# Norm transposes tile by tile, a modulation pair moved into the routing, first-layer loads issued by GpSimd

**Trace summary.** How to read it: one execution, slowest core, us unless ns; L and a number is a source line. 1 busy time by engine, 2 the same in 40 slices (tenths; PEclk the granted TensorE clock), 3 DMA queues, 4 the chain that set the end, 5 groups by cost and what they waited for, 6 DMA issues and landing times.

```text
span 1498.1 us, 31700 instructions
## 1 busy us (share of the span) xinstructions
PE 1218.3 (81%) x12850; PEld 666.9 (45%) x12851; DVE 578.4 (39%) x1305; ACT 208.6 (14%) x432; POOL 198.6 (13%) x348
## 2 busy tenths in 40 slices
PE   3999999879999999667996899978888765666664
PEld 1546454355555554333553775544444332333332
DVE  0192152257777777444776331541111101010102
ACT  3103310330000000000001332131000000000001
POOL 0004021011111111110110020112121101010100
PEclk9999999979999999999998899989999888888887
DMA  9531663598999979999999337787999999999995
GB/s 326 201 110 57 229 249 120 217 373 333 418 421 419 406 303 421 419 420 420 418 421 401 114 120 274 267 339 297 422 402 395 419 418 421 419 423 417 422 418 208
DMA packets 101562, 497.96 MB, mean 332 GB/s; under 512 B 10948, under 2 KB 13748, under 8 KB 85012
## 3 DMA queue, kind: packets, MB, share of 16 engines
q1 hardware_dynamic: 94004, 483.56, 80.2%
q0 software_dynamic: 4896, 7.98, 1.5%
q10 hardware_dynamic: 2624, 5.88, 1.0%
HBM read 498.73 MB, written 4.23 MB: 336 GB/s over the span
## 4 chain that ended last, share of the span: by engine, by line
PE 37%; SPq 18%; DMA 11%; DVE 5%; issue 4%; ACT 3%; DVEq 0%; POOL 0%; POOLq 0%
SPq L735 17%; PE bank L1456 13%; PE bank L1481 7%; PE bank L1471 5%; DMA work<-in_expert_w_out 4%; DMA ring<-in_expert_w_in 4%; PE bank L1205 3%; DVE resid L1578 2%; DMA states<-in_expert_w_in 2%; PE bank L1356 2%; ACT msb L937 2%; PE bank L1279 2%; PE bank L1462 2%; PE bank L1160 1%; PE bank L1179 1%
## 5 line engine op out<-in xcount | busy, mean ns | idle before, releaser
L1456 PE MATMUL bank<-ring,msb 128*32 128x256 f32 x3520 | 233.7, 410 | 81.8 <-DMA ring<-in_expert_w_in 62.9
L1578 DVE TENSOR_TENSOR resid<-bank,resid 128x512 f32<-128x512 f32 x384 | 238.0, 682 | 118.0 <-PE bank L1481 118.0
L937 ACT ACTIVATE msb<-bank 128x256 f32<-128x256 f32 (+1 forms) x194 | 70.4, 363 | 928.8 <-PE bank L1456 844.4
L1456 PEld LDWEIGHTS bank<-ring,msb 128*32 128x32 f32 x3520 | 112.2, 116 | 192.2 <-DMA ring<-in_expert_w_in 79.6
L1824 DVE COPY msb<-bank 128x256 f32<-128x256 f32 x87 | 36.5, 419 | 294.2 <-PE bank L1446 293.9
L1471 PE MATMUL bank<-ring,msb 128*32 128x256 f32 x1760 | 117.8, 412 | 38.8 <-DMA ring<-in_expert_w_out 30.4
L906 POOL COPY work<-work 128x256 f32<-128x256 f32 x88 | 34.9, 397 | 718.2 <-issue 356.4
L1205 PE MATMUL bank<-actT,ring 128*128 128x512 f32 (+1 forms) x384 | 124.3, 486 | 1.9 <-DMA ring<-in_w_in 1.9
L1481 PE MATMUL bank<-work 32*128 32x256 f32 x1408 | 105.5, 415 | 6.4 <-DVE msb L1843 4.6
L892 POOL DMA_INDIRECT work<-h_rows,gidx x88 | 90.1, 1024 | 75.0 <-POOL gidx L889 73.3
L1471 PEld LDWEIGHTS bank<-ring,msb 128*32 128x32 f32 x1760 | 58.6, 116 | 85.0 <-issue 40.0
(11 more groups left out here) (204 smaller groups left out, 1097.0 us busy)
## 6 DMA issues: line engine op xcount, KB each, us to landing
ring<-in_expert_w_in SPq DMA_DIRECT2D x84, 2048.0 KB, 27.9
ring<-in_expert_w_out SPq DMA_DIRECT2D x42, 2048.0 KB
ring<-in_w_mod SPq DMA_DIRECT2D x24, 2048.0 KB, 12.6
actT<-in_expert_w_in SPq DMA_DIRECT2D x22, 2048.0 KB
states<-in_expert_w_in SPq DMA_DIRECT2D x22, 2048.0 KB
work<-in_expert_w_out SPq DMA_DIRECT2D x22, 2048.0 KB
ring<-in_w_in SPq DMA_DIRECT2D x8, 2048.0 KB
ring<-in_w_out SPq DMA_DIRECT2D x4, 2048.0 KB
```

Of the source, the lines that this page charges most:

```text
L937: return act.activation(o, i, func, **kw)
L1456: ins = mm(PS[1][q, 0:256], xeT[:, c % 2, BLK * (c // 2):BLK * (c // 2 + 1)], w[:, k, 256 * g:256 * (g + 1)], start=c == 0, stop=c == KT - 1)
L1578: ins = tt(v, PS[4 + g].rearrange("p (t n) -> p t n", t=2), v, ALU.add)
```

**Timings so far.**

| | before |
|---|---|
| time, median of 3 (lowest to highest) | 1500.94 us (1500.25 to 1502.07) |
| profiled execution: its own time, its span | 1500.66 us, 1498.1 us |
| busy: TensorE, VectorE, ScalarE, GpSimd | 1218.3, 578.4, 208.6, 198.6 us |
| DMA | 497.96 MB, mean 332 GB/s |
| chain that ended last | PE 37%, SyncE's queue 18%, DMA 11%, DVE 5%, issue 4% |

**Reference program.**

```python
for l in range(2):
    sh1, sc1, ga1, sh2, sc2, ga2 = adaln(c, w_mod[l], b_mod[l])      # silu(c) @ w + b; the same for c_ctx
    cols = (rms_norm(x, g_norm1[l]) * (1 + sc1) + sh1) @ w_in[l]     # q, k, v, g, z, conv, short conv, pool
    y = concat([gla(cols), conformer(cols), short_conv(cols), pooling(cols)])
    x = x + ga1 * (y @ w_out[l])                                     # context tokens too, in the first layer
    m = rms_norm(x, g_norm2[l]) * (1 + sc2) + sh2
    x = x + ga2 * hier_moe(m, ...)      # top-1 of 4 groups, top-2 of its 8 experts, w_in 1024x1024, w_out 512x1024
return rms_norm(x, g_final)
```

**Change tried.** Norm: TensorE transposes a token tile as soon as it is scaled, over all eight channel blocks, where it worked block by block over all tiles. In the first norm of a layer VectorE does the scaling, after each reciprocal. For the second norm, the reciprocals of early tiles come earlier in VectorE's order. Modulation pair: the products `next` 2 and 3 and the transposes `nextT` 1 leave the end of the scan and go into the routing, with banks of their own; slots are dealt out and experts' chunks ordered accordingly. The transposes of the loop's first tokens go ahead of `tables`. The small vectors' transposes (`vec`) go behind the first input projections. A ScalarE square root on a dummy value follows the expert loop. The small loads of the first layer are issued by GpSimd instead of SyncE.

```diff
@@ -148,10 +148,7 @@
             steps += [("next", 0), ("next", 1)]
-    steps += [("out", last, 0), ("out", last, 1)]
-    if l + 1 < DEPTH:
-        steps += [("next", 2), ("next", 3), ("nextT", 1)]
-    return steps
+    return steps + [("out", last, 0), ("out", last, 1)]
@@ -183,9 +180,8 @@
             jobs += [(("mod", 2 * i), "A"), (("mod", 2 * i + 1), "A")] + turned_jobs("modT", i)
-    jobs += [(("vec",), "D")]
     jobs += [(("norm", 0, k), "AD"[k % 2]) for k in range(KT)]
-    jobs += [(("cgate", 0), "A"), (("ca", 0), "D"), (("cgate", 1), "A"), (("ca", 1), "D")]
+    jobs += [(("cgate", 0), "A"), (("ca", 0), "D"), (("cgate", 1), "A"), (("ca", 1), "D"), (("vec",), "D")]
     jobs += [(("scb", 0), "A"), (("scb", 1), "A"), (("scc", 0), "A"), (("scc", 1), "A")]
@@ -203,8 +199,15 @@
     jobs += [(("htok", t, h), "A") for t in range(nt) for h in range(2)]
-    jobs += [(("cnt",), "D"), (("pos",), "D"), (("blocks",), "D"), (("first", 0), ""), (("first", 1), ""), (("tables",), "D")]
+    more = l + 1 < DEPTH
+    jobs += [(("next", 2), "A")] * more + [(("cnt",), "D"), (("pos",), "D"), (("blocks",), "D")]
+    jobs += [(("next", 3), "A")] * more + [(("first", 0), ""), (("first", 1), "")]
+    jobs += (turned_jobs("nextT", 1) if more else []) + [(("tables",), "D")]
     return [((l,) + k, c) for k, c in jobs]
+BANK_OF = {("blocks",): 1, ("next", 3): 2, ("first", 0): 4, ("first", 1): 5, ("nextT", 1, 0): 6, ("nextT", 1, 1): 7,
+           ("tables",): 3}
@@ -231,7 +234,7 @@
             i = self.at[key]
-            b = min(held, key=held.get)
+            b = BANK_OF.get(key[1:], min(held, key=held.get))
             self.where[key], self.last[key] = b, held[b]
@@ -261,10 +264,8 @@
     slots = [0, 1, 2, 3] if l == 0 else []
-    slots += [0, 1, 2, 3, 0] + [1, 2, 1, 2, 3, 1] + [2, 1, 0, 3]
-    if l + 1 < DEPTH:
-        slots += [0, 3, 0, 3]
-    return slots
+    slots += [0, 1, 2, 3, 0] + [1, 2, 1, 2, 3, 1]
+    return slots + ([3, 1, 0, 2] + [0, 2, 0, 2] if l + 1 < DEPTH else [2, 1, 0, 3])
@@ -617,6 +618,9 @@
             ins.then_inc(s_oneh, 1)
+            if l + 1 < DEPTH:
+                shift_scale(l, 1, "nextT")
+            first_tokens()
@@ -654,7 +658,7 @@
                 nonlocal n
-                eng.dma_start(o, i).then_inc(s_par, 16)
+                eng.dma_start(o, i).then_inc(s_par[l], 16)
                 n += 1
@@ -716,13 +720,6 @@
                     sp.dma_start(slot_view(key), src).then_inc(slot_ready[s], 16)
-                    if l == 0 and local == 3:
-                        sp.wait_ge(s_setup, 4)
-                        load_params(sp, 0)
-                        sp.dma_start(cst[:, INV:], t_in["consts"][:, INV:]).then_inc(s_inv, 16)
-                        b = t_in["b_mod"][1].rearrange("(i p k) -> p i k", p=P, k=KT)
-                        sp.dma_start(bnext[:, :, :], b[:, 0:2, :]).then_inc(s_next, 16)
-                        sp.dma_start(gnext[:, :], t_in["g_norm1"][1].rearrange("(p k) -> p k", k=KT)).then_inc(s_next, 16)
@@ -734,10 +731,13 @@
-                early = ((0, 1), (0, 0)) if l + 1 < DEPTH else ((0, 0), (2, 0), (0, 1))
-                for e, c in early + ((0, 2),) + ((2, 0),) * (l + 1 < DEPTH) + ((2, 1), (2, 2), (1, 0), (1, 1), (1, 2)):
+                if l + 1 < DEPTH:
+                    ahead = (0, 1), (0, 0), (0, 2), (2, 1), (1, 0), (2, 0), (2, 2), (1, 1), (1, 2)
+                else:
+                    ahead = (0, 0), (2, 0), (0, 1), (0, 2), (2, 1), (2, 2), (1, 0), (1, 1), (1, 2)
+                for e, c in ahead:
                     s = expert_slot(e, c)
-                    if s in (0, 3):
+                    if s < 4:
                         key = [k for k in stream(l) if chunks.where[k][0] == s][-1]
@@ -827,6 +827,15 @@
                 pool.memset(S0, 0.0).then_inc(s_setup, 1)
+                if l == 0:
+                    s, landed = chunks.where[(0, "mod", 1)]
+                    pool.wait_ge(slot_ready[s], landed)
+                    pool.wait_ge(s_setup, 6)
+                    load_params(pool, 0)
+                    pool.dma_start(cst[:, INV:], t_in["consts"][:, INV:]).then_inc(s_inv, 16)
+                    b = t_in["b_mod"][1].rearrange("(i p k) -> p i k", p=P, k=KT)
+                    pool.dma_start(bnext[:, :, :], b[:, 0:2, :]).then_inc(s_next, 16)
+                    pool.dma_start(gnext[:, :], t_in["g_norm1"][1].rearrange("(p k) -> p k", k=KT)).then_inc(s_next, 16)
                 n = POOL_N if nt == TILES else POOL_X
@@ -894,7 +903,6 @@
-                pool.memset(ye[1], 0.0).then_inc(b_ye[l], 1)
                 got(pool, "D", l, "blocks")
@@ -906,7 +914,10 @@
                     pool.sem_inc(s_mark, 1)
-                    if isinstance(k, int):
+                    if isinstance(k, int) and k == 0:
+                        if l + 1 < DEPTH:
+                            pool.wait_ge(made, jobs.at[(l, "nextT", 1, 1)] + 1)
+                        pool.memset(ye[1], 0.0).then_inc(b_ye[l], 1)
                         pool.wait_ge(s_tab, l + 1)
@@ -956,19 +967,18 @@
                     act.wait_ge(s_gend, l)
-                scratch = xn[:, 0 if t == 1 else t, :]
+                scratch = xn[:, t, :] if n else work[:, 4096 + 1024 * (t % 2):5120 + 1024 * (t % 2)]
                 link(act.activation(scratch, X[:, t, :], ACT.Square, accum_out=ss[:, t:t + 1]))
...
-                for t in range(tiles + 1):
-                    if t < tiles:
-                        root_of_squares(l, n, t)
-                    if t >= 1 and l < DEPTH:
-                        act.wait_ge(s_rstd, norm_base(l, n) + t)
-                        act.activation(xn[:, t - 1, :], X[:, t - 1, :], ACT.Copy,
-                                       scale=rstd[:, t - 1:t]).then_inc(s_xn, 1)
+                for t in range(tiles):
+                    root_of_squares(l, n, t)
+                    if n == 1:
+                        act.wait_ge(s_rstd, norm_base(l, n) + t + 1)
+                        act.activation(xn[:, t, :], X[:, t, :], ACT.Copy,
+                                       scale=rstd[:, t:t + 1]).then_inc(s_xn, 1)
@@ -1077,13 +1087,10 @@
                           "next": lambda n: mod_rows(l, n, "next")}
-                late = [("next", 2), ("next", 3)]
                 for k in gla_steps(l):
-                    if k[0] in stages and k not in late:
+                    if k[0] in stages:
                         stages[k[0]](k[1])
                 norm(l, 1, nt)
-                for k in late[0:2 * (l + 1 < DEPTH)]:
-                    stages[k[0]](k[1])
                 act.wait_ge(s_modv, 2 * l + 2)
@@ -1099,10 +1106,14 @@
                     act.dma_start(dst, htok[:, t, :]).then_inc(s_hd, 16)
+                if l + 1 < DEPTH:
+                    mod_rows(l, 2, "next")
                 act.wait_ge(s_ddh, 2 * l + 1)
...
                 copy(rr[3][:, 0:nt], rr[2][:, 0:nt], ACT.Exp).then_inc(s_eg, 1)
+                if l + 1 < DEPTH:
+                    mod_rows(l, 3, "next")
                 act.wait_ge(s_pool, xg_clear[l])
@@ -1117,6 +1128,7 @@
                     copy(sil, gate_T, ACT.Silu).then_inc(b_sil[l], 1)
+                act.activation(warm, const("eps"), ACT.Sqrt)
@@ -1170,14 +1182,15 @@
             def norm_T(l, n, tiles):
-                pe.wait_ge(s_xn, sum(TILES + LAYER_T[i] for i in range(l)) + TILES * n + tiles)
-                for k in range(KT):
-                    bank = open_(l, "norm", n, k)
-                    for t in range(tiles):
+                for t in range(tiles):
+                    pe.wait_ge(s_xn, norm_base(l, n) + t + 1)
+                    for k in range(KT):
+                        bank = PS[jobs.where[(l, "norm", n, k)]] if t else open_(l, "norm", n, k)
                         v = xn[:, t, :].rearrange("p (q k) -> p k q", k=KT)[:, k, :]
                         ins = tr(bank[:, t * P:(t + 1) * P], v, ident)
-                    ins.then_inc(made, 1)
+                        if t == tiles - 1:
+                            ins.then_inc(made, 1)
@@ -1188,12 +1201,6 @@
                     mod_T(l, i)
-                pe.wait_ge(s_par, 16 * N_PAR * (l + 1))
-                bank = open_(l, "vec")
-                for m in range(2):
-                    ins = tr(bank[:, VEC_ROWS * m:VEC_ROWS * (m + 1)], vecs[0:VEC_ROWS, m * P:(m + 1) * P],
-                             ident[0:VEC_ROWS, 0:VEC_ROWS])
-                ins.then_inc(made, 1)
                 norm_T(l, 0, TILES)
@@ -1210,6 +1217,12 @@
                     ins = channels(w, m, "ca", m)
+                pe.wait_ge(s_par[l], 16 * N_PAR)
+                bank = open_(l, "vec")
+                for m in range(2):
+                    ins = tr(bank[:, VEC_ROWS * m:VEC_ROWS * (m + 1)], vecs[0:VEC_ROWS, m * P:(m + 1) * P],
+                             ident[0:VEC_ROWS, 0:VEC_ROWS])
+                ins.then_inc(made, 1)
                 w = chunk(l, "win", 1)
@@ -1399,6 +1412,8 @@
+                if l + 1 < DEPTH:
```

(58 more changed lines are left out.)

**Estimate beforehand.** The prediction took TensorE to be busy almost throughout the mixing stages and to pace the first expert loop until about 520 us; 2 + 6.5 + 6.5 + 5.5 = 20.5 us, taken as 19.5, gave 1481.5 us, range 1471 to 1492.

**After the run.** Change in run time: -1.4%.

The changed kernel takes 1480.66 us (median of 4 runs, 1477.2 to 1482.3), where the kernel before took 1500.67 us beside it: the ratio is 0.9862, with a 95% interval of 0.9843 to 0.9881. The forecast was 1481.5 us. The profiled execution took 1480.28 us, its span is 1478.4 us.

The account below looks back on a forecast made before the run.

Parts of the forecast that it names:

- The router product ends 7 us earlier: Layer 0's second norm: with transposes tile by tile, the router product ends about 302 us instead of 309, 7 us saved.
- The pair costs 3.5 us inside the routing: Layer 0's routing: the modulation pair's products and transposes return there, partly in its gaps, taking 3.5 us back.
- The 3 us forecast for the first tokens' transposes ahead of the tables: Layer 0's loop start at 334.22 us: transposing the first tokens ahead of the tables takes about 3 us from it.
- Time saved before a loop passes into it, within the DMA's slack of 10 us: Expert loops: time saved before one passes into it, as far as the DMA's slack of roughly 10 us there allows.
- the 6.5 us forecast: Layer 0's second norm and routing up to the expert loop: net saving of 6.5 us.
- Layer 1's entry gives 6.5 us, as a quarter of the transposes remains: Layer 1 entry: VectorE scales, the table load moves ahead, a quarter of 6.55 us of transposes remains; 6.5 us saved.
- Layer 1's norm gives 3.5 us, the early tokens 2: Layer 1's second norm, 3.68 us of transposes after both tiles, gives 3.5 us; the early tokens give 2.
- At the start 2 us go, as the weights no longer queue behind the small loads: First input projection: its 1.90 us wait for weights goes, as GpSimd issues the small loads; about 2 us saved.

**Why the prediction came out right, and where it erred.**

The forecast of 1481.5 us met 1480.66 us partly by luck: two of its terms were wrong by about as much in opposite senses, and a gain of 4.4 us that it had not named made up for terms that came out smaller.

The main cause of the outcome: the chains of latency between the big stages became shorter in four places. Of 19.7 us of span, 6.7 came through layer 0's expert loop from the norm and routing ahead of it, 5.4 from the entry into layer 1, 4.2 from layer 1's norm and routing, and 4.4 from the last loop and the end. The rest, 1.2 won at the start and 2.2 lost in layer 1's mixing, is no more than executions of the same code differ there. No one part carries it. The transposes by tile, the pair and the loads alone gave 10.6 us (1489.58 against 1500.17 us); the small moves alone (earlier reciprocals, scaling on VectorE, early tokens, the table load ahead) gave 12.9 us (1487.23); both together 20.0 us. Both halves kept the later transposes of the small vectors and the new chunk order, so the two gains count those twice. Undone singly, the transposes by tile cost 3.3 us (1483.99 us, with intervals that overlap), and the pair's move nothing (1480.66 us).

**Forecast: The router product ends 7 us earlier.** The mechanism was right, the size too small: from the end of the scan's products to the end of the router product it took 19.24 us before and 9.73 after, 9.5 us less. The forecast had overlooked that VectorE held the last residual for 2.52 us, waiting in its order for ScalarE's square roots of earlier tiles; the change takes the reciprocals out of that place. With the transposes by tile but the old reciprocals, that hold of 2.52 us was there again, and with transposes block by block but the new reciprocals the router product ended 13.45 us after the scan.

**Forecast: The pair costs 3.5 us inside the routing.** This step failed: the pair costs nothing there. Its two products of 1.92 us each fill gaps of 2.49 us (a wait for VectorE) and 2.07 us (whose cause the profile doesn't show), and from the end of the router product to the loop's first product the routing takes 20.1 us with the pair and 21.7 us with only the pair put back ahead of the norm. What the forecast missed is the clock: the first blocks' product, 64 instructions, took 3.66 us in all five profiled kernels with the pair in the routing, and 5.74 to 6.57 us in the three without it, the kernel before among them. The granted clock around that product was 1.00 after the change (310 to 315 us) and 0.58 before it (322 to 329 us). Work in the gaps went together with the higher of TensorE's two levels (2.4 GHz) for what followed. Of the stage, the pair's move is worth 6.0 us (29.84 against 35.87); of the time nothing, since the loop gives it back. The 3 us forecast for the first tokens' transposes ahead of the tables came out: with them late again, and the other small moves undone, that part of the routing took 22.95 us instead of 20.1.

**Forecast: Time saved before a loop passes into it, within the DMA's slack of 10 us.** This step failed too. The stage ahead of the loop saved 14.2 us, more than twice the 6.5 us forecast, and the loop gave 7.5 us back. The slack, seen at 520 us, lies behind a place where there is none. Counted from the scan's end, the lead over the kernel before was 14.2 us at the loop's first product, 9.0 after a wait of 4.68 us at 328 us for rows whose store landed 19.05 us after its issue, among the chunks, 8.1 after a wait of 1.2 us near 425 us for an expert's chunk that was on its way, and 6.7 at the last scatter. Before the change TensorE had no such waits up to 535 us.

In all seven changed kernels (the whole change and six with a part undone or added), whatever the stage had saved (7 to 14 us), the waits for chunks between about 400 and 445 us brought the lead down to 4.9 to 8.7 us, nearly in the order in which SyncE had issued the first refill, the first chunk for a slot freed in the loop. After the change the first expert's last product that reads such a slot ended at 339.42 us, but SyncE was issuing 24 small loads for layer 1 from 326.34 to 343.95 us and issued the refill at 345.25, 5.8 us after the slot was free (before the change it was 3.5 us: loads until 351.32, refill at 353.08); from 340 to 345 us the DMA moved 83 GB/s, and from 350 to 430 us, when the late chunk was wanted, 415 to 421 GB/s without a pause. With SyncE holding the chunks until the rows had landed, the loop's second tokens came 5 us sooner, but those small loads took 28.6 instead of 17.6 us, the refill came 4.1 us later after the scan's end, and 10.9 us of waits for chunks stood in place of 5.9 us of waits: 1481.5 us, no gain. That the late refill is what eats the saving fits all seven runs; none moves those small loads, so it is argued and not tested, and what the rows alone would cost stays open.

So 6.5 us forecast and 6.7 us measured for layer 0 is an agreement of errors, and luck: a stage mis-sized by 7.7 us and a loop that passed on less than half.

**Forecast: Layer 1's entry gives 6.5 us, as a quarter of the transposes remains.** 5.4 us came, by another way. The transposes still take 6.38 us after their start at 816.88 us: VectorE's last additions of the loop run until 815.87 us and the first tile's reciprocal stands behind them, so that the tiles come within 3 us of each other, while TensorE at 1.6 us a tile (a quarter of 6.38) doesn't keep up. The granted clock was 0.60 there (816 to 824 us), behind a wait of 3.56 us; 32 such transposes took 3.74 us at 0.90 at the start of the kernel. The gain is that they start earlier, 5.6 us after the last scatter began instead of 11.5 us.

**Forecast: Layer 1's norm gives 3.5 us, the early tokens 2.** Both terms were somewhat too large: measured were 2.7 us to the end of the router product (11.54 to 8.86) and 1.5 us behind it, 4.2 in all.

**Forecast: At the start 2 us go, as the weights no longer queue behind the small loads.** Not shown. The weights' wait of 1.90 us is gone, but the fourth modulation product began at 34.25 us instead of 32.85, and with only the small loads put back on SyncE one run took 1476.28 us. In the six kernels whose first projection didn't wait for weights, its start, 42.8 to 46.0 us, went with the granted clock; in the two where it did, the kernel before among them, it was 45.0 us.

Not forecast: the last loop and the end took 4.4 us less. 1.28 us of it is ScalarE's table load, which the dummy square root moves ahead of the last product (at 1463.89 us, where it stood at 1489.25 between the last sums). Another 1.7 us is the loop's first product, which took 1.93 us instead of 3.62 in all six kernels with the early tokens and the dummy square root; their stretch took 476.4 to 477.6 us. With the dummy gone and the tokens late, that product took 3.57 us and the stretch 480.9 us, as before (480.8). A last 1.7 us is the last expert's product at the higher clock (1.93 instead of 3.59 us), which a kernel can't count on: in the others' profiles it took up to 3.5 us.

**What to carry to other kernels.**

A microsecond saved ahead of a streamed loop is worth what the loop's first late arrival lets through, so look for the first chunk or row that would have to come earlier, and not only for idle time of the DMA further on. See also what stands ahead of that chunk in its queue: here 24 small loads, 17.6 us of issuing, stood ahead of the first refill in SyncE's order. In a chain that crosses engines, look at what an in-order engine has queued between its useful steps: reciprocals that waited for another engine's square roots cost 2.5 us in the middle of a residual. When parts of a change overlap, run each half alone, and see that the halves share nothing: here 10.6 and 12.9 us, with two moves in both, made 20.0, and single parts undone showed 0 and 3.3.

**What the runs showed of the hardware.**

Two independent products of 1.92 us put into TensorE's gaps in the routing cost nothing there (20.1 us with them, 21.7 without): they went with a granted clock of 1.00, and the 64 instructions behind them took 3.66 us instead of 5.74 with only the products moved out, and 6.45 in the kernel before.

A store of 2.1 MB from ScalarE's queue, in four parts issued from 301.93 to 306.42 us, landed at 325.47 us while SyncE's chunks kept the DMA at 412 GB/s. The Trainium skill, "DMA: Bandwidth & Descriptors", section "Queues, rings and completion order", says that a DMA engine takes its queues in turn, packet by packet. The trace agrees in that the store is not served ahead of the chunks; which share it got, no run here isolates. With the chunks held back until it had landed, the store was in 7.2 us after its last part was issued, instead of 19.05.

Loads issued by GpSimd took it about 0.5 us each, 24 of them from 22.30 to 34.97 us, and the modulation chunk beside them was used at 33.8 to 34.5 us in five kernels, against 32.9 to 33.3 us in the three with the loads on SyncE.
